# Ada variables 2 and 3 between the state-space steps, and a quarter of the output projection ahead of the samples' attention values

**Trace summary.** The page is one execution under the profiler, slowest core; times in us unless marked ns, Lnnn a source line. Parts: engine busy times, 40 slices in busy tenths (PEclk is TensorE's granted clock), DMA queues, the critical chain, the costliest instruction groups (busy, mean ns, idle before and its releaser), DMA issues. The chain is left out here.

```text
span 1856.2 us, 22920 instructions
## 1 busy us (share of the span) xinstructions
PE 1634.3 (88%) x8863; PEld 698.0 (38%) x8864; DVE 509.6 (27%) x1186; ACT 276.5 (15%) x539; POOL 90.5 (5%) x125
## 2 busy tenths in 40 slices
PE   4899998799998985899999999999999999999940
PEld 2457553364343423333333333333333333333310
DVE  5376561042331248311111111111111111111129
ACT  3110001232221111111111111111111111111010
POOL 5001003010000000000000000000000000000022
PEclk9889999896998895899999999999999999999975
DMA  9985228842998513659997999999999999999951
GB/s 305 385 309 200 92 93 274 316 161 87 376 370 334 198 65 147 256 207 423 422 422 303 422 422 423 423 422 422 423 422 423 422 423 423 422 423 422 422 214 51
DMA packets 124324, 592.59 MB, mean 319 GB/s; under 512 B 13345, under 2 KB 18177, under 8 KB 65097
## 3 DMA queue, kind: packets, MB, share of 16 engines
q1 hardware_dynamic: 106320, 548.21, 73.4%
q0 software_dynamic: 7680, 23.14, 3.7%
q10 hardware_dynamic: 10274, 20.53, 3.1%
HBM read 564.65 MB, written 27.16 MB: 319 GB/s over the span
## 5 line engine op out<-in xcount | busy, mean ns | idle before, releaser
L1978 PE MATMUL bank<-ring,BC 128*64 128x512 f32 x2176 | 505.7, 594 | 34.9 <-DMA ring<-in_exp_w_up 34.0
L1978 PEld LDWEIGHTS bank<-ring,BC 128*64 128x64 f32 x2176 | 166.4, 137 | 367.7 <-issue 295.3
L1995 PE MATMUL bank<-ring,BC 128*64 128x512 f32 x1088 | 241.0, 595 | 0.0
L1957 PE MATMUL bank<-H,BC 128*64 128x512 f32 x840 | 204.8, 592 | 1.9 <-DVE slot_f L1876 1.9
L1893 DVE TENSOR_TENSOR BC<-BC,bank 64x512 f32<-64x512 f32 x34 | 23.5, 692 | 528.1 <-ACT BC L1922 528.1
L1995 PEld LDWEIGHTS bank<-ring,BC 128*64 128x64 f32 x1088 | 75.1, 137 | 140.0 <-issue 135.9
L1673 PE MATMUL bank<-ring,MT 128*128 128x512 f32 x256 | 121.3, 629 | 0.7 <-ACT MT L731 0.7
L1957 PEld LDWEIGHTS bank<-H,BC 128*64 128x64 f32 x840 | 66.0, 137 | 122.2 <-issue 119.4
L1563 PE MATMUL bank<-ring,MT 128*128 128x512 f32 x192 | 90.0, 624 | 10.8 <-DMA ring<-in_w_in 9.9
L1922 ACT ACTIVATE BC<-bank 64x512 f32<-64x512 f32 x34 | 20.0, 588 | 411.4 <-PE bank L1978 411.4
L279 PE MATMUL bank<-ring,cT 128*32 128x512 f32 x512 | 63.2, 618 | 15.4 <-DMA ring<-in_ada_w 15.4
(11 more groups left out here) (394 smaller groups left out, 1326.0 us busy)
## 6 DMA issues: line engine op xcount, KB each, us to landing
ring<-in_exp_w_gate SPq DMA_DIRECT2D x128, 1024.0 KB, 22.0
ring<-in_exp_w_up SPq DMA_DIRECT2D x128, 1024.0 KB, 24.0
ring<-in_exp_w_down SPq DMA_DIRECT2D x128, 1024.0 KB, 21.0
ring<-in_ada_w SPq DMA_DIRECT2D x96, 1024.0 KB, 11.2
ring<-in_w_in SPq DMA_DIRECT2D x20, 1024.0 KB, 7.9
y_dram<-BC ACTq DMA_DIRECT2D x68, 256.0 KB, 7.7
ring<-in_w_out SPq DMA_DIRECT2D x16, 1024.0 KB, 10.3
y_dram<-X POOLq DMA_DIRECT2D x4, 1024.0 KB, 11.0
```

What stands on the lines that cost most here:

```text
L1957: mm = pe.matmul(bank[64 * h:64 * h + 64, i, :], sel[:, b, :], H[:, b, 512 * q:512 * q + 512], start=(b == 0), stop=(b == 2))
L1978: mm = pe.matmul(bank[64 * i:64 * i + 64, 2, :], xT[:, q // 2, k % 4, 64 * (q % 2):64 * (q % 2) + 64], ring[:, j, 512 * (k % 4):512 * (k % ...
L1995: mm = pe.matmul(bank[64 * (c % 2):64 * (c % 2) + 64, 4 + c // 2, :], aT[:, j, :], ring[:, 8 + j, 512 * c:512 * c + 512], start=(j == 0), ...
```

**Starting point.**

- median of 3 runs: 1855.4 us (1853.98 to 1856.75)
- profiled execution: 1858.02 us, span 1856.2 us
- mean granted TensorE clock: 0.935
- PE busy: 1634.3 us (88%)
- DVE / ACT / POOL busy: 509.6 / 276.5 / 90.5 us
- DMA: 592.59 MB, mean 319 GB/s

**Reference program.**

```python
mod = silu(c) @ ada_w + ada_b     # (2048 x 12288): variables 0..5 = shift1, scale1, gate1, shift2, scale2, gate2
h = LN0(x) * (1 + scale1) + shift1
q, k, v, u = split(h @ w_in)      # 1024, 256, 256, 1024 columns
attn = window_attention(rotary(q), rotary(k), v)      # 16 heads of 64, 4 kv heads, window 128; samples use a cache
s_t = Abar * s_(t-1) + Bbar @ u_t                     # S5: 64 groups x 16 channels, 64 complex states
y = Re(C s_t) + D * u_t
z = gelu(y); ssm = z * sigmoid(z @ glu_w + glu_b)
o = concat(rms(attn) * g_attn, rms(ssm) * g_ssm) @ w_out       # 2048 x 2048
x = LN1(alpha * x + gate1 * o)
h2 = LN0(x) * (1 + scale2) + shift2
x = LN2(alpha * x + gate2 * moe(h2))                  # 32 experts, top 2 within the top group
```

**Patch.**

- Variables 2 and 3 (32 chunks, `ADA_SSM`) are multiplied in steps of four chunks, two behind each half of `ssm_in`, the first ahead of the twelve chunks of w_in, the rest in the first seven. They accumulate in banks 5 and 6. For that the inputs of a state-space step take two banks (3 and 4) where they took four, so `ssm_in` runs in halves of two row groups, and VectorE reads them in another layout.
- Units carry variables 4 and 5 alone, 3 to 6 chunks each; quarter 0 of the projection's state-space half is multiplied ahead of the samples' values, and quarters 1 to 3 in units 0 to 5. Units 6 and 7 have no projection.
- The matmuls that spread gate1 over the tokens (gx) use one bank and alternate with the samples' value matmuls; the root mean square's column sums are 8 wide matmuls into one row, turned by 3 small ones, in place of 24 with one column.
- The round trip of the samples' values through DRAM is issued by GpSimd, and SyncE only loads chunks.

```diff
@@ chunk_plan
+ADA_SSM = [[(2 + i // KD, i % KD) for i in range(4 * s, 4 * s + 4)] for s in range(8)]
+ADA_FIRST = [(4, 0)]
+ADA_UNIT = [[(4, k) for k in range(1 + 3 * u, 4 + 3 * u)] for u in range(5)]
+ADA_UNIT += [[(5, k) for k in range(0, 4)], [(5, k) for k in range(4, 10)], [(5, k) for k in range(10, 16)]]
...
+    plan += [("ada", v, k) for v, k in ADA_SSM[0]]
     for j in range(12):
-        plan += [("qkv", QKV_ORDER[j // 4], j % 4)] + [("ada", 2, k) for k in ADA2[j]]
+        plan += [("qkv", QKV_ORDER[j // 4], j % 4)] + [("ada", v, k) for v, k in (ADA_SSM[j + 1] if j < 7 else [])]
     plan += [("glu", v, 0) for v in range(4)]
+    plan += [("out", 0, 2), ("out", 0, 3)] + [("ada", v, k) for v, k in ADA_FIRST]
     for i in range(8):
-        plan += [("out", i // 2, 2 + i % 2)] + [("ada", v, k) for v, k in ADA_UNIT[i]]
+        plan += ([("out", 1 + i // 2, 2 + i % 2)] if i < 6 else []) + [("ada", v, k) for v, k in ADA_UNIT[i]]
@@ SyncE; the same 17 transfers go to GpSimd's queue, behind the squares of the gate
-                load_chunks(sp, n_glu + 5, n_out + PRE_RING)
-
-                sp.wait_ge(S("so_ready"), 4)
-                for g in range(NKV):
-                    for r in range(REP):
-                        sp.dma_start(attn_dram...)
-                sp.wait_ge(S("so_out"), 256)
-                sp.dma_start(att[0:NS, 2, :], attn_dram).then_inc(S("so_in"), 16)
-                load_chunks(sp, n_out + PRE_RING, len(plan))
+                load_chunks(sp, n_glu + 5, len(plan))
@@ VectorE
-                mod_out(2, 6)
+                mod_out(2, 5)
+                mod_out(3, 6)
@@ TensorE, ssm_in
+                def ssm_in(m, l):
+
+                    if l:
+                        pe.wait_ge(S("ssmx_ps"), 4 * m + 2)
+                    elif m:
+                        pe.wait_ge(S("ssmx_free"), m)
                     for c in range(2):
                         for r in range(QC):
-                            for q in range(4):
+                            for q in (l, 2 + l):
                                 g = slice(32 * q, 32 * q + 32)
-                                mm = pe.matmul(bank[:, X_BANK + q, NC * c:NC * c + NC], BT[c][g, r, m, :], UT[g, m, r, :],
+                                x = NC * (2 * l + c)
+                                mm = pe.matmul(bank[:, X_BANK + q // 2, x:x + NC], BT[c][g, r, m, :], UT[g, m, r, :],
                                                start=(r == 0), stop=(r == QC - 1))
@@ TensorE, the twelve chunks
                     if s < 7:
-                        ssm_in(s + 1)
+                        ssm_in(s + 1, 0)
+                        ada_ssm(s + 1, 0)
+                        ssm_in(s + 1, 1)
                     if 1 <= s < 9:
                         ssm_out(s - 1)
+                    if s < 7:
+                        ada_ssm(s + 1, 1)
                     if s == 9:
                         pe.wait_ge(S("ssmx_free"), 8)
-                    for k in ADA2[s]:
-                        ada_step(pe, 2, k, 6)
@@ TensorE, after the samples' transposed probabilities
+                pe.wait_ge(S("glu_sig"), 8)
+                pe.wait_ge(S("mod_ready"), 2)
+                pe.wait_ge(S("ssm_ready"), 8)
+                project(0, 0)
+                pe.wait_ge(S("ssm_ready"), 16)
+                project(0, 1)
+                pe.wait_ge(S("spt_ready"), 4)
+                for m in range(8):
+                    pe.wait_ge(S("sq_ready"), m + 1)
+                    mm = pe.matmul(bank[0:1, 3, 0:T], ones[:, 0:1], gate[:, m, :], start=(m == 0), stop=(m == 7))
+                mm.then_inc(S("rs_ps"), 1)
+                pe.wait_ge(S("y_free"), 8)
+                for x in range(8):
+                    g, n0, n = x % 4, (0, P)[x // 4], (P, NS)[x // 4]
+                    if x:
+                        pe.wait_ge(S("gx_ready"), x)
+                    pe.matmul(bank[0:n, 7, :], con[32 * g:32 * g + 32, C_SEL + n0:C_SEL + n0 + n],
+                              MOD[32 * g:32 * g + 32, 0, :], start=True, stop=True).then_inc(S("gx_ps"), 1)
...
+                    out = bank[:, x // 2, 256 * (x % 2):256 * (x % 2) + 256]
+                    pe.matmul(out, PTc[:, x, :], VC[:, x, :], start=True, stop=False)
+                    mm = pe.matmul(out, PTn[:, x, :], qkv[0:NS, 2, DA + DKV:DA + 2 * DKV], start=False, stop=True)
...
+                mm.then_inc(S("so_ps"), 1)
+                pe.wait_ge(S("gx_ready"), 8)
+                for v, k in ADA_FIRST:
+                    ada_step(pe, v, k, 7)
@@ TensorE, the units
-                    q = i // 2
-                    if i % 2 == 0 and q:
-                        pe.wait_ge(S("out_free"), 2 * q)
-                        pe.wait_ge(S("x_smp"), q)
-                    project(q, i % 2)
+                    q = 1 + i // 2
+                    if i < 6:
+                        if i % 2 == 0:
+                            pe.wait_ge(S("out_free"), 2 * q)
+                            pe.wait_ge(S("x_smp"), q)
+                        project(q, i % 2)
```

More of the change, by code:

```diff
@@ L362, in build @@
         SP = BCf[:, 1024:1536]
+        rs_row = Hf[0:1, 2704:2704 + T]
         sq_out = BCf[:, 1536:1792]
@@ L419, in _ @@
                       .then_inc(S("state_out"), 16)
-                load_chunks(sp, n_glu + 5, n_out + PRE_RING)
-                sp.wait_ge(S("so_ready"), 4)
-                for g in range(NKV):
-                    for r in range(REP):
-                        sp.dma_start(attn_dram.rearrange("(b t) (h d) -> h t b d", b=NB, h=NH)[REP * g + r],
-                                     OS[32 * g + 4 * r:32 * g + 4 * r + 4, :, :]).then_inc(S("so_out"), 16)
-                sp.wait_ge(S("so_out"), 256)
-                sp.dma_start(att[0:NS, 2, :], attn_dram).then_inc(S("so_in"), 16)
-                load_chunks(sp, n_out + PRE_RING, len(plan))
+                load_chunks(sp, n_glu + 5, len(plan))
                 sp.wait_ge(used, len(plan))
@@ L535, in _ @@
                       .then_inc(S("sq_ready"), 1)
+                pool.wait_ge(S("so_ready"), 4)
+                for g in range(NKV):
+                    for r in range(REP):
+                        pool.dma_start(attn_dram.rearrange("(b t) (h d) -> h t b d", b=NB, h=NH)[REP * g + r],
+                                       OS[32 * g + 4 * r:32 * g + 4 * r + 4, :, :]).then_inc(S("so_out"), 16)
+                pool.wait_ge(S("so_out"), 256)
+                pool.dma_start(att[0:NS, 2, :], attn_dram).then_inc(S("so_in"), 16)
                 pool.wait_ge(S("o_ps"), 8)
@@ L702, in _, with parts_out @@
                       .then_inc(S("spt_ready"), 1)
+                def parts_out(q):
+                    act.wait_ge(used, out_done(q))
+                    if q:
+                        act.wait_ge(S("sum_ps"), q)
+                    nc.scalar.copy(SP, bank[:, OUT_BANKS[q][2], :]).then_inc(S("parts_ready"), 1)
+                act.wait_ge(S("kv_out"), 16 * 20)
+                parts_out(0)
                 act.wait_ge(S("ssm_ready"), 16)
@@ L707, in _ @@
                     dst = GX[0] if i < 4 else GX[2]
-                    nc.scalar.copy(dst[:, 512 * (i % 4):512 * (i % 4) + 512], bank[0:dst.shape[0], 4 + i % 2, :])\
+                    nc.scalar.copy(dst[:, 512 * (i % 4):512 * (i % 4) + 512], bank[0:dst.shape[0], 7, :])\
                       .then_inc(S("gx_ready"), 1)
-                act.wait_ge(S("rs_ms"), 2)
-                nc.scalar.activation(srms[:, 0:2], srms[:, 0:2], ACT.Sqrt).then_inc(S("rs_sqrt"), 1)
-                nc.scalar.activation(srms[0:NS, 2:3], srms[0:NS, 2:3], ACT.Sqrt).then_inc(S("rs_sqrt"), 1)
+                    if i == 4:
+                        act.wait_ge(S("rs_ms"), 3)
+                        nc.scalar.activation(srms[:, 0:2], srms[:, 0:2], ACT.Sqrt).then_inc(S("rs_sqrt"), 1)
+                        nc.scalar.activation(srms[0:NS, 2:3], srms[0:NS, 2:3], ACT.Sqrt).then_inc(S("rs_sqrt"), 1)
                 def exps(i):
@@ L743, in samples_out @@
                       .then_inc(S("ssq_ready"), 1)
[L745 to L752, removed]
                 exps(0)
@@ L756, in _ @@
                         exps(i + 1)
-                    if i % 2:
-                        parts_out(i // 2)
+                    if i % 2 and i < 6:
+                        parts_out(1 + i // 2)
                     if i:
@@ L996, in _ @@
                     n *= 2
+                h_quarter(3)
                 ca_part(0, 3)
-                h_quarter(3)
                 a4r, a4i = spread_mid(co[:, CR, :], NB), spread_mid(co[:, CI, :], NB)
@@ L1020, in states, with pairs @@
                     cs, sn = tab[:, 0, q4, :], tab[:, 1, q4, :]
-                    x = bank[:, X_BANK:X_BANK + 4, 0:2 * NC].rearrange("p q (c j) -> p c q j", c=2)
-                    xr, xi = x[:, 0, :, NSC:NC], x[:, 1, :, NSC:NC]
+                    x = bank[:, X_BANK:X_BANK + 2, 0:4 * NC].rearrange("p h (l c j) -> p c h l j", l=2, c=2)
```

(84 more changed lines are left out.)

**Forecast.** TensorE and the DMA take turns as the limit, so only lost time, some 71 us, can be won. From 1855.4 us, 45 (20, 12 and 13) come off and 5 are added: 1815 us, range 1796 to 1835.

**Outcome.** The edit saved 1.3% of the run time.

The changed kernel takes 1831.24 us (median of 4 runs, 1828.73 to 1834.03), the kernel before 1856.08 us (4 runs, 1853.98 to 1858.67). The ratio is 0.9866 with a 95% interval of 0.9845 to 0.9887: 25 us less.

What follows compares the result with a forecast made beforehand.

Steps and rivals of the forecast that it cites:

- The main cause: From the state-space steps on: only lost time can be won, about 45 of some 71 us; hardly any work leaves PE.
- Moving the chunks takes the transfers out of the way: First stretch from 285 us, last w_in chunks: 20 of 27 lost us come back, where the transfers fall away.
- The attention units and the last projection behind them: Units and behind: 13 of 26 lost us come back, as chunks a unit fall from 6 to 7 to about 4.
- The samples' values: Samples' stretch: 12 of 17 lost us come back, with full-width matmuls ahead and mixed in, and loading no longer stopping.
- the halved state-space inputs and the new waits: State-space steps, and units 6 and 7 without a projection: two row groups instead of four and new waits cost about 5 us.
- its unlikely case: State-space steps: halved inputs take twice 18.2 us, low clock stays, 10 us of waits saved, about 1864 us; slower 0.04.

**Why the prediction was right, and which steps were not.**

The forecast was 1815 us, 1796 to 1835, faster; measured were 1831.2 us against 1856.1, 25 us less. The main cause was named rightly: the time comes from waits for weight transfers, and from the low clock around those waits, not from less work. In the kernel before TensorE waited 25.3 us for ada and w_in chunks between the state-space steps and the last projection, in the changed kernel not at all. That this is the main cause is shown by one run: with variable 2's 16 chunks alone put back behind the last chunks of w_in the changed kernel took 1855.5 us, no faster than the kernel before (ratio 0.9984), and TensorE's waits there for w_in and ada chunks were back at 10.1 and 6.5 us.

That the time fell inside the range was in part luck. One part of the change that the prediction had not seen, a swap of two calls on VectorE, gave about 9 us. With the swap undone the kernel took 1839.9 us, above the upper end of the range.

1. **Moving the chunks takes the transfers out of the way: 20 us expected in the stretch of the last w_in chunks.** Right: 20.9 us by the traces (77.6 us became 41.8, of which 14.9 us are moved work). Why it happened was told only in half. With the ada transfers cut to a quarter in the kernel before, that stretch gave back 10.5 us and one w_in chunk still waited 8.5 us. The ada chunks stood between w_in chunks in a ring of six, so those could not be fetched early, and the late load shared the DMA with the samples' caches; the second half of the gain is put down to these two by the trace, not by a run of its own.
2. **The attention units and the last projection behind them: 13 us expected, since the units carry fewer chunks.** Right in size: 12.5 and 2.3 us, with the new waits in the two units without a projection (3.0 and 1.2 us) already taken off. That transfers were the loss there is shown: with the ada transfers cut to a quarter the units of the kernel before took 21.1 us less. How much is owed to fewer chunks and how much to the projection's place was not tested.
3. **The samples' values: 12 us expected back, because full-width matmuls come ahead of that stretch and mix with it, and because loading no longer stops. This step failed.** It gave 0.3 us: 36.9 us became 54.6, of which 18 us are moved work, and the granted clock was 0.50 for about 34 us, where it had been 0.50 for about 37. None of the projection's full matmuls is mixed in: the last ended at 420 us, and at 431 us the clock fell. Full matmuls ahead of this stretch of thin ones did not carry the clock through it. Nor did loading go on: from 421.5 to 456.8 us SyncE issued no chunk, as all slots were full, and in the kernel before too its next slot came free only after its work on the samples' values was done. With the same quarter of the projection spread over the stretch, two full matmuls in each of eight steps, the clock stayed at 1.00 and the kernel took 1818.8 us, 12 us less than the changed kernel (14 by the ratios), which is about what the forecast had counted on.
4. **About 5 us for the halved state-space inputs and the new waits. This term was mis-sized.** The inputs alone cost 15.2 us, since two row groups side by side take as long as four (1.11 and 1.13 us for a batch), and TensorE had no slack in the steps: before the change it was busy there for 101.9 of 103 us. The halves alone, put into the kernel before, cost 12.0 us (1870.05 against 1858.01). The prediction's 5 us came from no row; it kept the doubling of these inputs (18.2 us before) for its unlikely case. The new waits in the units, part of the same term, took 4.2 us more.
5. **A step left out: the swap of two VectorE calls.** The last quarter of the normalised input now comes ahead of a table that is needed later, and TensorE, which waited 5.9 us for that quarter, no longer waits. The state-space steps begin 8.9 us earlier. With the swap undone the kernel took 1839.9 us, 8.7 us more (6 us by the ratios), and the wait was 6.5 us.

Gains of 45 us were forecast, and those terms gave 36.0 (20.9, 12.5, 2.3 and 0.3, the new waits taken off); the swap added 8.9; the halves cost 15.2, where 5 stood for all costs. The sum of the traces is -36.0 - 8.9 + 15.2 = -29.7 us, which is what lies between the two profiled executions; between the medians it is 25. The forecast of 40 us less was too high mainly by the samples' stretch (12) and the halves (10), with the swap (9) on the other side.

**What to carry to other kernels.**

Where one ordered ring feeds all weights, look for stretches in which TensorE is full and DMA idle, and move the transfer-heavy, matmul-light chunks there; the gain is the idle time and the low clock of the stretches they leave, and the work itself cost the same in either place here. Price what the move needs in the full stretch (here a second pass of half-filled row groups, 12 to 15 us) with the same care, since nothing hides it. A run of thin matmuls can keep TensorE busy and still lose the clock, as here from 431 to 465 us; full matmuls helped inside that run and not ahead of it. Look also at whether a load that starts late waits for its slot in the ring or for the engine that issues it: here it was the slot.

**What was not expected of the hardware.**

- The clock fell to 0.50 while PE was busy: in the changed kernel at about 431 us, eleven microseconds after the last full 512-column matmuls, behind column sums (128 by 1), 32-row matmuls and 256-column ones, and it came back at about 465 us, three to four microseconds into the next projection.
- Matmuls of 32 rows and 72 columns cost by the batch and not by the number of row groups side by side: 16 records in two row groups took 1.11 us, 32 records in four 1.13 us.
- TensorE waited 8.5 us for one w_in chunk of 1 MB though the neighbouring chunks were a quarter of their size. The chunk took 16.4 us from issue to landing, with GpSimd's queue moving more than half of the bytes meanwhile (2.42 of 4.51 MB).
